# First gate tile of the attention layer computed in the last attention slots, with weight buffers and projection banks shared by both stages

## The diff under test

`raw`, `wh`, `wl` and the three PSUM banks of the projections are allocated once for both stages. The attention stage loads and splits gate weights 0 and 1 behind those of the last unit, and projects gate tile 0 in the five slots that follow the last unit's projection, 15 matmuls a slot. The statistics of a group are stored ahead of its last output. The combination begins with Silu of tile 0 and projects tiles 1 to 7; `f_turn` comes after all three chunks, from tile 1 on; the shares of tile 0 are spread in one go behind tile 1 (before: one chunk behind each chunk of tile 1). The lists of loads, splits and waits follow. Cut to its core:

```diff
@@ attend_stage, sync @@
+                src = w_att[n // 3, n % 3] if n < 3 * UNITS else w_z[n - 3 * UNITS]
+                sp.dma_start(raw[:, n % 2], src).then_inc(raw_in[n % 2], 16)
...
             def store(unit):
                 g, pair = divmod(unit, PAIRS)
-                sp.wait_ge(o_out, SLOTS * (unit + 1))
-                sp.dma_start(o_scratch[g][pair], o_sb[:, unit % 2]).then_inc(o_stored, 16)
                 if pair == PAIRS - 1:
                     sp.wait_ge(expd, 4 * SLOTS * (unit + 1))
                     by_class(st[:, g % 2].rearrange("p i h s -> p i (h s)"), st_scratch[g], g, st_stored[g])
+                sp.wait_ge(o_out, SLOTS * (unit + 1))
+                sp.dma_start(o_scratch[g][pair], o_sb[:, unit % 2]).then_inc(o_stored, 16)
@@ attend_stage, tensor @@
+            z_share = -(-3 * CHUNK_MMS // SLOTS)
+            for at, (proj, s, (scoring, turning, summing)) in enumerate(slots()):
...
                 if proj is not None:
                     project(proj, PER_SLOT * s, PER_SLOT * (s + 1))
+                elif at < (UNITS + 1) * SLOTS:
+                    project(UNITS, z_share * s, min(z_share * (s + 1), 3 * CHUNK_MMS))
@@ combine_stage @@
-        raw = m.sb("raw", [P, 2, KT, P])
-        wh = m.sb("wh", [P, 2, KT, P], F32R)
-        wl = m.sb("wl", [P, 2, KT, P], F32R)
+        raw, wh, wl, zb = shared
...
+        def turns_after(n, c):
+
+            q = NCH * (n - 1) + c
+            return q if q < FT else None
@@ combine_stage, sync @@
-            w_load(0)
             for g in range(GROUPS):
...
-            w_load(1)
             f_load(0)
             f_load(1)
+            w_load(2)
+            w_load(3)
             sp.wait_ge(sel_out, 1)
             o_load(0)
-            o_load(1)
-            for n in range(KT):
-                if n + 2 < KT:
+            for n in range(1, KT):
+                if n >= 2 and n + 2 < KT:
                     w_load(n + 2)
-                for q in (2 * n, 2 * n + 1):
-                    f_store(q)
-                    if q + 2 < FT:
-                        f_load(q + 2)
-                if n >= 1:
-                    y_store(n - 1)
-                    if n + 1 < KT:
-                        o_load(n + 1)
+                for c in range(NCH):
+                    q = turns_after(n, c)
+                    if q is not None:
+                        f_store(q)
+                        if q + 2 < FT:
+                            f_load(q + 2)
+                if n == 1:
+                    o_load(1)
+                y_store(n - 1)
+                if n + 1 < KT:
+                    o_load(n + 1)
@@ combine_stage, scalar @@
-            w_split(0)
+            for c in range(NCH):
+                gates(0, c)
+            act.wait_ge(shares, 3 + GROUPS)
+            act.activation(part[:], share[:], ACT.Exp).then_inc(exps, 1)
             act.wait_ge(sel_in, 16)
             act.copy(select[:], select_raw).then_inc(sel_out, 1)
-            act.wait_ge(shares, 3 + GROUPS)
-            act.activation(part[:], share[:], ACT.Exp).then_inc(exps, 1)
-            w_split(1)
...
+            w_split(2)
+            for n in range(1, KT):
+                for c in range(NCH):
+                    gates(n, c)
+                    if turns_after(n, c) is not None:
+                        f_evac(turns_after(n, c))
+                if n + 2 < KT:
+                    w_split(n + 2)
+                if n == 1:
                     act.wait_ge(cleared, 1)
                     for c, (lo, cnt) in enumerate(CHUNKS):
                         act.wait_ge(c_turned, c + 1)
@@ combine_stage, tensor @@
-            for n in range(KT):
-                pe.wait_ge(w_lo, n + 1)
+            for n in range(1, KT):
+                if n >= 2:
+                    pe.wait_ge(w_lo, n - 1)
...
-                    if n >= 1:
-                        if n == 1 and c == 0:
-                            pe.wait_ge(sel_out, 1)
+                    if n >= 2:
                         spread_shares(n - 1, c)
-                    if c < 2:
-                        f_turn(2 * n + c)
-                if n == 0:
+                    if turns_after(n, c) is not None:
+                        f_turn(turns_after(n, c))
+                if n == 1:
                     pe.wait_ge(shares, SHARES)
...
+                    pe.wait_ge(sel_out, 1)
+                    for c in range(NCH):
+                        spread_shares(0, c)
```

More of the change, by code:

```diff
@@ L400, in chunk_slot, with attend_stage @@
     return (CHUNK_MMS * (c + 1) - 1) // PER_SLOT
-def attend_stage(nc, w_att, tables, masks_d, ident_d, hT, o_scratch, st_scratch, a, ab_d, decay_d,
+def attend_stage(nc, w_att, w_z, shared, tables, masks_d, ident_d, hT, o_scratch, st_scratch, a, ab_d, decay_d,
                  seeds, placed_d):
@@ L406, in attend_stage @@
         m = Mem(nc, ctx, "att")
-        raw = m.sb("raw", [P, 2, KT, P])
-        wh = m.sb("wh", [P, 3, KT, P], F32R)
-        wl = m.sb("wl", [P, 3, KT, P], F32R)
+        raw, wh, wl, pj = shared
         rope = m.sb("rope", [P, 2, TOK])
@@ L430, in attend_stage @@
         st = m.sb("stats", [P, 2, TILES, HEADS, 2])
-        pj = m.ps("pj", [P, 3, 512])
         sc = m.ps("sc", [P, 2, 512])
@@ L477, in raw_load @@
                     sp.wait_ge(w_lo, n - 1)
-                sp.dma_start(raw[:, n % 2], w_att[n // 3, n % 3]).then_inc(raw_in[n % 2], 16)
+                src = w_att[n // 3, n % 3] if n < 3 * UNITS else w_z[n - 3 * UNITS]
+                sp.dma_start(raw[:, n % 2], src).then_inc(raw_in[n % 2], 16)
             def swap(unit, which):
@@ L539, in _ @@
             for proj in range(UNITS):
-                if proj + 1 < UNITS:
-                    raw_load(3 * (proj + 1) + K_TILE)
-                    raw_load(3 * (proj + 1) + Q_TILE)
+                raw_load(3 * (proj + 1) + K_TILE)
+                raw_load(3 * (proj + 1) + Q_TILE)
                 swap(proj, K_TILE)
@@ L721, in _ @@
                         split_hi(3 * proj + V_TILE)
[L722 to L726, removed]
+                    if s == 2:
+                        split_hi(3 * (proj + 1) + K_TILE)
+                    if s == 4:
+                        split_hi(3 * (proj + 1) + Q_TILE)
         @block.vector
@@ L809, in _ @@
                         rotate(proj, K_TILE)
-                        if proj + 1 < UNITS:
-                            split_lo(3 * (proj + 1) + K_TILE)
+                        split_lo(3 * (proj + 1) + K_TILE)
                     if s == 4:
                         rotate(proj, Q_TILE)
-                        if proj + 1 < UNITS:
-                            split_lo(3 * (proj + 1) + Q_TILE)
+                        split_lo(3 * (proj + 1) + Q_TILE)
         @block.tensor
@@ L889, in project @@
                         last.then_inc(chunk_done, 1)
-            for proj, s, (scoring, turning, summing) in slots():
+            z_share = -(-3 * CHUNK_MMS // SLOTS)
+            for at, (proj, s, (scoring, turning, summing)) in enumerate(slots()):
                 if summing is not None:
@@ L901, in _, with combine_stage @@
                     project(proj, PER_SLOT * s, PER_SLOT * (s + 1))
-def combine_stage(nc, w_z, ident_d, select_d, hT, o_scratch, st_scratch, y_scratch, placed_f, f_scratch):
+                elif at < (UNITS + 1) * SLOTS:
+                    project(UNITS, z_share * s, min(z_share * (s + 1), 3 * CHUNK_MMS))
+def combine_stage(nc, w_z, shared, ident_d, select_d, hT, o_scratch, st_scratch, y_scratch, placed_f, f_scratch):
     GH = GROUPS * HEADS
@@ L933, in combine_stage @@
         select_raw = o[:].rearrange("p b g t -> p (b g t)")[:, 0:UNITS * P].rearrange("p (u c) -> p u c", u=UNITS)
-        zb = m.ps("z", [P, NCH, 512])
         bc = m.ps("spread", [P, NCH, 512])
@@ L952, in w_load @@
             def w_load(n):
-                if n >= 2:
-                    sp.wait_ge(w_lo, n - 1)
+                if n >= 4:
+                    sp.wait_ge(w_lo, n - 3)
                 sp.dma_start(raw[:, n % 2], w_z[n]).then_inc(raw_in[n % 2], 16)
@@ L1010, in w_split, with gates @@
             def w_split(n):
-                act.wait_ge(raw_in[n % 2], 16 * (n // 2 + 1))
+                act.wait_ge(raw_in[n % 2], 16 * (n // 2))
+                if n >= 4:
+                    act.wait_ge(z_done, NCH * (n - 3))
+                act.copy(wh[:, n % 3], raw[:, n % 2]).then_inc(w_hi, 1)
+            def gates(n, c):
+                lo, cnt = CHUNKS[c]
+                if n >= 1:
+                    act.wait_ge(z_done, NCH * (n - 1) + c + 1)
                 if n >= 2:
-                    act.wait_ge(z_done, NCH * (n - 1))
-                act.copy(wh[:, n % 2], raw[:, n % 2]).then_inc(w_hi, 1)
+                    act.wait_ge(y_done, NCH * (n - 2) + c + 1)
+                act.activation(gate[:, n % 2, lo:lo + cnt], zb[:, c, 0:cnt], ACT.Silu).then_inc(gated, 1)
             def f_evac(q):
@@ L1022, in f_evac @@
                        .then_inc(f_out, 1)
```

(53 more changed lines are left out.)

## The program it belongs to

```python
def _attention_mixer(hn, w_in, w_out):
    b, s, _ = hn.shape
    proj = hn @ w_in
    qkv = proj[..., :N_ATT_GROUPS * 3 * ATT_WIDTH].reshape(b, s, N_ATT_GROUPS, 3, HEADS_PER_GROUP, HEAD_DIM)
    z = proj[..., N_ATT_GROUPS * 3 * ATT_WIDTH:]
    cos, sin = _rope_tables(s)
    outs, lses = [], []
    for g, (window, dilation) in enumerate(GROUP_PATTERNS):
        q = _rope(qkv[:, :, g, 0], cos, sin)
        k = _rope(qkv[:, :, g, 1], cos, sin)
        v = qkv[:, :, g, 2]
        o, lse = _dilated_window_attention(q, k, v, dilation, window // (2 * dilation))
        outs.append(o)
        lses.append(lse)
    wts = jax.nn.softmax(jnp.stack(lses, axis=0), axis=0)
    o = jnp.einsum('gbsh,gbshd->bshd', wts, jnp.stack(outs, axis=0))
    y = o.reshape(b, s, ATT_WIDTH).astype(hn.dtype) * jax.nn.silu(z)
    return y @ w_out
```

## The kernel as it stood

| what | value |
|---|---|
| median of 3 runs (lowest, highest) | 2436.84 us (2435.55, 2439.59) |
| the profiled execution's own time, span of its trace | 2437.28 us, 2435.4 us |
| busy share of the span: PE, VectorE, ScalarE, GpSimd | 91%, 46%, 33%, 36% |
| last matmul of attention ends, first matmul of the combination starts | 1418.3 us, 1435.1 us |
| first transfer of the combination is issued | 1427.93 us |
| last matmul of the combination ends | 1591.3 us |

### One profiled run, no edit

One profiled execution on the slowest core, in us unless ns is written; L12 is line 12 of the kernel. 1 busy time (PEld: TensorE's weight loads), 2 busy tenths in 40 slices (PEclk: granted clock), 3 DMA queues, 4 the chain that ended last, 5 costly groups with the idle time before them and its releaser, 6 DMA issues. The chain is left out here.

```text
span 2435.4 us, 36279 instructions
## 1 busy us (share of the span) xinstructions
PE 2219.4 (91%) x13738; PEld 1850.8 (76%) x13738; DVE 1108.6 (46%) x2358; ACT 796.8 (33%) x2038; POOL 886.6 (36%) x1326
## 2 busy tenths in 40 slices
PE   4999999999999999999999959979699996859798
PEld 3788888888888888888888848858588775747687
DVE  6233343344434444433343424453345799844433
ACT  4233333333333333333333332232333311242221
POOL 0776666666666666651121103220011111501200
PEclk6999999999999999999999989989899998879899
DMA  4122322222223222222322157855455454944433
GB/s 160 48 59 83 92 91 87 81 81 84 89 85 95 92 83 81 81 90 59 88 60 79 33 185 259 280 201 173 186 163 171 150 179 140 275 155 156 138 128 121
DMA packets 150314, 300.77 MB, mean 123 GB/s; under 512 B 33408, under 2 KB 89472, under 8 KB 146816
## 3 DMA queue, kind: packets, MB, share of 16 engines
q1 hardware_dynamic: 150144, 298.48, 38.6%
HBM read 179.18 MB, written 87.79 MB: 110 GB/s over the span
## 5 line engine op out<-in xcount | busy, mean ns | idle before, releaser
L886 PE MATMUL att_pj<-hT_hi,att_wh 128*128 128x512 f32 (+1 forms) x1728 | 616.8, 357 | 9.7 <-DVE att_wl L732 7.7
L886 PE MATMUL att_pj<-hT_hi,att_wl 128*128 128x512 f32 (+1 forms) x1728 | 616.4, 357 | 0.0
L886 PE MATMUL att_pj<-hT_lo,att_wh 128*128 128x512 f32 (+1 forms) x1728 | 615.3, 356 | 0.0
L630 POOL TENSOR_TENSOR att_sw<-att_sw,att_rope 128x1280 f32<-128x1280 f32 x48 | 200.0, 4167 | 544.3 <-DMA att_sw<-att_t 544.1
L886 PEld LDWEIGHTS att_pj<-hT_hi,att_wh 128*128 128x128 f32 x1728 | 327.4, 189 | 59.7 <-DVE att_wl L732 9.7
L886 PEld LDWEIGHTS att_pj<-hT_lo,att_wh 128*128 128x128 f32 x1728 | 327.3, 189 | 45.1
L886 PEld LDWEIGHTS att_pj<-hT_hi,att_wl 128*128 128x128 f32 x1728 | 327.1, 189 | 43.5
L654 ACT ACTIVATE att_pr<-att_pr,att_stats 128x128 f32<-128x128 f32 (+2 forms) x480 | 213.1, 448 | 271.6 <-DVE att_stats L746 271.6
L692 ACT COPY att_t<-att_pj 128x512 f32<-128x512 f32 (+1 forms) x216 | 107.8, 507 | 319.4 <-PE att_pj L886 319.4
L609 POOL TENSOR_TENSOR att_prod<-att_power,att_ab 128x128 f32<-128x128 f32 x416 | 161.4, 419 | 8.4
L732 DVE TENSOR_TENSOR att_wl<-att_raw,att_wh 128x1024 fp32r<-128x1024 f32 x72 | 92.4, 1283 | 148.5 <-ACT att_wh L643 148.5
(11 more groups left out here) (252 smaller groups left out, 4052.8 us busy)
## 6 DMA issues: line engine op xcount, KB each, us to landing
att_raw<-in_w_att_dram SPq DMA_DIRECT2D x72, 512.0 KB, 3.5
att_sw<-att_t SPq DMA_DIRECT2D x192, 160.0 KB, 3.8
o_scratch<-att_o SPq DMA_DIRECT2D x24, 640.0 KB, 5.6
comb_o<-o_scratch SPq DMA_DIRECT2D x24, 640.0 KB, 6.4
placed_f<-att_place SPq DMA_DIRECT2D x8, 1024.0 KB, 4.4
e_scratch<-att_place SPq DMA_DIRECT2D x8, 1024.0 KB, 4.5
comb_fpre<-placed_f SPq DMA_DIRECT2D x16, 512.0 KB, 5.9
f_scratch<-comb_ft SPq DMA_DIRECT2D x16, 512.0 KB, 3.6
```

Source lines behind the costliest of these rows:

```text
L630: pool.tensor_tensor(sw[:], sw[:], rope[:, 1], ALU.mult).then_inc(sin_done, 1)
L886: last = pe.matmul(pj[:, c % 3, 0:n], w[:, which, kt], h[:, kt, lo:lo + n], start=(r == 0), stop=(r == CHUNK_MMS - 1))
```

## Expected

Where the change acts, TensorE was not the limit: it idles in attention slots, then waits for the first spread through ScalarE. 0.4 - 14.8 + 7 + 3 + 0.8, about -3.5 us, gave 2433.5 us, range 2427 to 2442.

## On the chip

About level: a run takes 0.25% more time than it did.

The changed kernel takes 2442.82 us (median of 20 runs, 2435.81 to 2447.82) against 2436.16 us before (20 runs, 2431.14 to 2442.69): 1.0025 of before, 95% interval 1.0016 to 1.0035, 6 to 7 us slower. The runs of each kernel spread over about 12 us, so the two profiled executions show only part of that: spans of 2438.3 and 2435.4 us, 2.9 us apart.

A forecast was written before the change was run, and what follows sets the result against it.

The forecast's parts named there:

- attention ends 7.5 us later: Last attention slots: tile 0's 72 matmuls cost about 14 us, 6.5 us of it filling TensorE's idle time, so attention ends 7.5 us later.
- forecast near 1434: Start of the combination: statistics stored earlier give back some 1.5 us, so it begins about 6 us later, near 1434 us.
- the first spread of the softmax shares comes at 1465.5 us: Combination, behind tile 1: the spread needs three f_turn rounds, each held by a store, and ScalarE's copies; 1465.5 us, as before.
- tile 2 some 7 us behind it: Combination: three spreads alone, 3.2 us each by the last ones, take some 7 us with their start, then tile 2.
- the low clock: Tile 2 in the combination: about 3 us lost to the low clock after TensorE idles.
- the 3.5 us forecast: Net change of the whole kernel: 0.4 - 14.8 + 7 + 3 + 0.8, about -3.5 us.
- the later tiles keep their period: Combination behind tile 2: the later tiles were claimed to take the same period as before, with no further change.
- The strongest way to the other side: Combination start: f_turn stores queue behind output loads, about 10 us on two rounds; first spread near 1475, 2443 us; slower 0.15.

## Review

### Why the prediction was wrong

The forecast was 2433.5 us, 2427 to 2442; measured were 2442.8 us, 1.0025 of before.

The main cause: the change puts `f_turn`, the turning of blocks for the next layer, behind all three chunks of a tile instead of two (a tile is 128 columns of the gate, projected in chunks of 512, 512 and 256 tokens). Its two load buffers and one store buffer don't carry that pace while the outputs, attention outputs and weights of another tile go through the same queue. TensorE, which takes its work in order, stood still for it in tiles 1, 3 and 4 (3.31, 0.98 and 3.06 us), and behind the last of these waits the granted clock was 0.71 for 8 us. With two turns in most tiles and all else of the change kept, the kernel took 0.9965 of before; with three turns and one more buffer for loads and for stores, 0.9964. So the third turns cost 0.6% of the time, some 15 us, and the rest of the change together, the move of tile 0 with it, is worth about 0.35%, 8.5 us. With three turns a tile as its only change, the kernel before took 1.0045 of its time, some 11 us more.

Point by point:

- That attention ends 7.5 us later: 6.7 us, and the combination's first transfer came at 1432.29 us (forecast near 1434). Right: idle time in the slots took up the rest of some 14 us of matmuls.
- That the first spread of the softmax shares comes at 1465.5 us, and tile 2 some 7 us behind it: 1466.2 and 1472.6 us. Right, and tile 2 paid the low clock as forecast. At the end of its first chunk TensorE was 5.1 us ahead of before (1480.25 against 1485.35), of which the turn that was left for later takes 0.8: close to the 3.5 us forecast.
- That the later tiles keep their period: this step failed. Before, tiles 2 to 6 took 17.3 us each; in the changed kernel tile 3 took 19.4, tile 4 took 22.2 and tile 5, which began at the low clock, 20.1 us. From 5.1 us ahead TensorE fell to 2.9 us behind at the end of tile 7 (1586.34 against 1583.41). Of these 8 us, 7.5 are the one turn more that was left (0.8), the waits of the third turns in tiles 3 and 4 (0.98 + 3.06) and what followed the longer one: the turn behind it took 1.6 instead of 0.8 us and the next 512 chunk 7.5 instead of 5.6. The prediction counted the matmuls of the turns, not the time that a load gets. The load behind another tile's 3 MB now had 8.2 us until TensorE was ready for it, where there had been 14.8, and in tile 4 it took 11.2 us to land, where the one that answers to it before had taken 8.3.
- The strongest way to the other side, that stores of `f_turn` queue behind output loads and hold the first spread until near 1475, 2443 us, with a chance of 0.15: the time came true by luck. The stores did queue, and the loads with them, but not where the prediction had put it: the first spread came at 1466.2, and with two turns a tile only 4.9 us sooner, at 1461.3. In the profiled execution the larger part of the loss, 8 us, came in the steady tiles, which the prediction left out.

Why it needed both buffers: in the changed kernel's tile 4 the load of the third turn landed at 1532.8 us and the evacuation that frees its bank, held by a store, ended at 1532.7. The profile names the later one, the load. A third load buffer alone changed nothing (1.0024 of before; TensorE then waited 11.9 us for the evacuation), a second store buffer alone gave half (0.9991), both gave all (0.9964). The Trainium skill, Perfetto Trace Analysis, section "Optimization Strategy", says that the same gap, repeated on the engine that should be full, can mean too few buffers for the next tile; the trace agrees, with a gap ahead of the third turn of a tile (3.31, 0.98 and 3.06 us in tiles 1, 3 and 4) that was gone with the deeper rings. The Trainium skill, DMA: Bandwidth & Descriptors, section "Queues, rings and completion order", says that a DMA engine takes one queue's descriptors in ring order; that agrees with the load behind the 3 MB, which landed 11.2 us after its issue against a median of 5.5.

Open: the profiled pair shows 2.9 of the 6 to 7 us, and the profiled combinations with two turns a tile and with both buffers are 10 and 13 us shorter than with the change, where the medians say 15; how the waits vary from run to run was not measured. The 8.5 us were not split: the earlier store of the statistics and the spread of tile 0 in one go were not tried apart from the move, and another order of the queue was not tried.

### What to carry to other kernels

When work is moved out of a stage, the side jobs that rode along with it are packed closer: for every such job, compare the time between its load's issue and its use with the landing time behind the largest burst of the queue, in the steady tiles and not only at the start. A wait is put down to whatever came last; where two rings end within 0.1 us of each other, as here, deepening the named one alone can give nothing. A move that measures as a loss can hold a gain: undo its parts one at a time before it is dropped.

### What was not expected of the hardware

A short wait cost more than itself, but not every time. Behind the 3.31 us wait at 1458.72 the clock stayed at 1.00 (1458 to 1463 us), and so it did behind a wait of 2.80 us at 1535.36 in the kernel with the deeper ring for loads alone (1535.3 to 1541.7 us). What decides it is not shown here.
